# Asking for a head's projection weights one turn earlier, ahead of six casts in the same queue

### What does this kernel compute?

```python
for i in range(DEPTH):                        # DEPTH = 2
    xn = rms_norm(h, g_mix[i])
    mix = conformer_conv(xn, ...) if i == 0 else moba_attention(xn, ...)
    h = h + mix
    h = h + hier_moe(rms_norm(h, g_ffn[i]), ...)        # 16 experts, 2 per token
    h = h + sigmoid(rms_norm(h, g_ple[i]) @ ple_w_gate[i]) * (p[i] @ ple_w_proj[i])
```

```python
q, k, v = split(xn @ w_qkv)                   # per head: q = rms_norm(q), k = rms_norm(k)
# queries look at their own block of 256 keys (causal) and at up to 3 past blocks,
# chosen by q . mean(k of the block); ALiBi slopes are added; softmax; times v
out = concat_heads(probs @ v) @ w_o
```

### What does the change do?

In `pool_D` the block that loads head `hh + 2` is moved from the end of the loop body to its start. The wait and the three DMAs are the same; the loads stand ahead of the six casts of the same turn now (and ahead of the loads of `wo` in the last turn, where the condition is false).

```diff
             pool_load_head(1)
             n = 0
             for hh in range(NH):
+                if hh + 2 < NH:
+                    G.wait_ge(*pe_pj.at(hh, 'v', 3))
+                    pool_load_head(hh + 2)
                 if hh == NH - 1:
                     G.wait_ge(*pe_pj.at(NH - 1, 'v', 3))
                     for c in range(NC8):
...
                     G.wait_ge(*pe_pv.at(hh, work.index((jq, jq))))
                     cast(1, n // 3, n % 3)
                     n += 1
-                if hh + 2 < NH:
-                    G.wait_ge(*pe_pj.at(hh, 'v', 3))
-                    pool_load_head(hh + 2)
```

### What does the profiler show before the change?

The page is one execution under the profiler, slowest core; times in us unless marked ns, Lnnn a source line. Parts: engine busy times, 40 slices in busy tenths (PEclk is TensorE's granted clock), DMA queues, the critical chain, the costliest instruction groups (busy, mean ns, idle before and its releaser), DMA issues.

```text
span 2812.2 us, 35333 instructions; the slowest of 8 cores (2788.5 to 2812.2 us)
## 1 busy us (share of the span) xinstructions
PE 1964.1 (70%) x11760; PEld 1075.6 (38%) x11760; DVE 883.3 (31%) x1838; ACT 828.8 (29%) x1322; POOL 388.1 (14%) x469
## 2 busy tenths in 40 slices
PE   3999982932399983547776667666895459996366
PEld 1344430310155552323353445444651135553233
DVE  2321113432423321534332223222333433332343
ACT  2311015111122221334453344333522212221333
POOL 0010014111300012233000000000101120003133
PEclk9999995965699997667787788787897679998577
DMA  9899999994279987232044454455594039998433
GB/s 232 174 130 154 141 143 142 111 163 115 79 229 320 319 284 181 75 119 30 3 74 74 72 87 83 64 77 82 91 120 164 31 137 323 328 324 218 139 116 124
DMA packets 126128, 412.90 MB, mean 147 GB/s; under 512 B 34912, under 2 KB 34912, under 8 KB 101360
## 3 DMA queue, kind: packets, MB, share of 16 engines
q0 software_dynamic: 64544, 189.35, 41.0%
q1 hardware_dynamic: 60816, 220.07, 23.7%
q10 hardware_dynamic: 576, 1.05, 0.1%
HBM read 428.58 MB, written 205.78 MB: 226 GB/s over the span
## 4 chain that ended last, share of the span: by engine, by line
PE 58%; issue 18%; DMA 8%; DVE 6%; ACT 6%; POOL 2%; SPq 1%; ACTq 0%; another core or an unknown queue 0%; DVEq 0%; POOLq 0%
PE ps L880 12%; PE ps L562 8%; PE ps L892 6%; PE ps L1569 6%; PE ps L1446 4%; PE ps L550 4%; DMA wh<-w_qkv 3%; DMA gb<-ysd,slots 3%; PE ps L1594 2%; PE ps L1685 2%; PE ps L437 2%; PE ps L1428 2%; PE ps L1667 2%; PE ps L864 2%; PE ps L582 2%
## 5 line engine op out<-in xcount | busy, mean ns | idle before, releaser
L880 PE MATMUL ps<-xTT,ring 128*128 128x384 bf16 (+1 forms) x2304 | 358.0, 316 | 4.2 <-DVE xTT L1178 2.3
L1569 PE MATMUL ps<-xgD,wh 128*128 128x512 bf16 x512 | 169.0, 489 | 176.2 <-DMA wh<-w_qkv 93.4
L880 PEld LDWEIGHTS ps<-xTT,ring 128*128 128x128 bf16 x2304 | 216.2, 98 | 145.0 <-issue 10.9
L562 PE MATMUL ps<-glu,dg 128*128 128x512 bf16 x992 | 216.8, 381 | 6.3 <-DVE dg L652 6.3
L1751 ACT ACTIVATE pt<-ps,cst_s 128x512 bf16<-128x512 f32 (+1 forms) x288 | 182.1, 659 | 98.2 <-PE ps L1642 96.2
L1428 PE MATMUL ps<-cst_s,gb 128*128 128x128 f32 x256 | 62.1, 423 | 202.4 <-DVE gb L1489 202.4
L499 POOL DMA_DIRECT2D w<-w_moe x96 | 50.0, 521 | 1061.3 <-PE ps L1667 687.7
L437 PE MATMUL ps<-sq,ones_bf 128*128 128x512 bf16 x160 | 85.3, 561 | 143.6 <-ACT sq L454 80.9
L892 PE MATMUL ps<-ring,hdn 128*128 128x512 bf16 x800 | 181.5, 383 | 3.8 <-DVE hdn L1191 3.8
L454 ACT ACTIVATE sq<-h 128x512 bf16<-128x512 f32 x192 | 113.2, 623 | 228.1 <-PE ps L805 138.3
L1191 DVE TENSOR_TENSOR hdn<-ps,sgs 128x384 bf16<-128x384 f32 (+1 forms) x144 | 75.8, 528 | 307.3 <-PE ps L880 282.7
(11 more groups left out here) (215 smaller groups left out, 2739.4 us busy)
## 6 DMA issues: line engine op xcount, KB each, us to landing
w<-w_moe POOLq DMA_DIRECT2D x96, 1024.0 KB, 28.1
ring<-w SPq DMA_DIRECT2D x96, 1024.0 KB, 13.8
ysd<-ysb SPq DMA_DIRECT2D x96, 512.0 KB
xt<-xsd SPq DMA_DIRECT2D x32, 768.0 KB, 15.6
xsd<-zt SPq DMA_DIRECT2D x16, 1024.0 KB, 5.1
ysd<-zt SPq DMA_DIRECT2D x9, 1024.0 KB, 127.3
yT<-h SPq DMA_DIRECT2D x32, 256.0 KB, 2.3
h<-xT SPq DMA_DIRECT2D x28, 256.0 KB, 18.2
```

The source lines that it names most:

```text
L562: mm = T.matmul(PS[b][:], lhsT=dg[:, c % 2, j, :], rhs=glu[:, c, tt * TT + j:tt * TT + j + TT], start=j == 0, stop=j == 30)
L880: mm = T.matmul(PS[b][:, 0:n], lhsT=wsl(l, e, j, k, hc * 128, 128), rhs=xTT[:, e % 2, k, 0:n], start=k == 0, stop=k == NC8 - 1)
L1569: mm = T.matmul(PS[i][:], lhsT=wh[:, b, j, k, :], rhs=xgD[:, k, tts(tt)], start=k == 0, stop=k == NC8 - 1)
```

### What were the times without the change?

| | |
|---|---|
| time, median of 3 runs | 2814.63 us (2808.09 to 2821.88) |
| the profiled execution | 2813.22 us, span 2812.2 us (core 1, the slowest; cores from 2788.5 to 2812.2 us) |
| PE busy | 1964.1 us, 70% of the span |
| PE weight loads | 1075.6 us, 38% |
| DVE busy | 883.3 us, 31% |
| ACT busy | 828.8 us, 29% |
| POOL busy | 388.1 us, 14% |
| the DMA queue of POOL | 189.35 MB, 41.0% of 16 engines' span |
| mean granted clock of TensorE, by core | 0.817 to 0.826 |

### What did the forecast say?

Bound: PE's six waits for per-head weight loads in the attention stage. 91.5 us of wait plus 17.4 of clock, less 5.1 behind the first cast, gives 103.8; 2814.63 - 103.8 = 2711 us, range 2697 to 2733.

### Faster or slower?

Run time went down by 3.8%.

The changed kernel takes 2702.49 us (median; 2693.09 to 2720.59), the kernel before 2811.36 us in the same comparison: ratio (after over before) 0.9616, 95% interval 0.9557 to 0.9675, some 109 us less. The profiled execution took 2704.05 us, with core 3 the slowest (span 2702.9 us); before it was core 1.

What follows compares the result with a forecast made beforehand.

Steps and rivals of the forecast that it cites:

- The wait that goes: PE's six waits for the per-head weights `wh` before the projections of turns 1 to 6 vanish: 91.5 us gained.
- Turn 0 as a model: Turn n runs from head n's first score matmul to the next head's; turns 1 to 6 become 74.8 us: 103.8 gained.
- the 17.4 us for the clock ahead of the first cast: Turns 1 to 6, after the wait up to the first cast: PE's lower clock goes, 2.9 us a turn gained.
- the 5.1 us lost behind it: Turns 1 to 6 behind the first cast: 336.3 us become 6 x 56.9, a loss of 5.1 us.
- The first eight projection matmuls in about 1.9 us: Sign of being right, at the start of a turn's projections on PE; before the change turn 3 took 3.57 us.
- POOL's wait: POOL waits for head n's last value projection before the load; 15 us of slack before turn 0's first cast, cost 0.
- the casts, the DMA: Six casts in about 75 us instead of 92; DMA share in turns 1 to 6 rises to 0.63, cost 0.
- 1 (another wait in its place): Start of turns: `esl` and squares pile up on DVE, clock does not recover; 75.2 us gained, 2739 us; chance 0.07.
- 2 (the clock takes part): PE in turns 1 to 6 at granted clock 0.80, turns of 81.6 us; 63 us gained, 2752 us; chance 0.03.
- 3 (not ahead in time): Load backed up behind casts in their shared DMA queue, PE still waits; time as before, about 2813 us; chance 0.03.
- 4 (the lower clock throughout): PE in turns 1 to 6 at clock 0.50, turns of 121.6 us; 177 us lost, 2992 us; chance 0.02.
- The limit of 13/16 of the clock: Peak-current limit when several cores run dense matmuls; turns of 80.5 us, 69.6 us gained, 2745 us.

Runs made afterwards that it cites:

- the filled seam: Changed kernel plus 28 unread matmuls at the end of turns 0 to 6 (12 before the last product with v, 16 before the last transposes): 2684.5 us, ratio 0.9544.

### Why was the prediction right or wrong?

The time, 2702.49 us, lies in the range of 2697 to 2733 us, 8.5 us under the 2711 of the forecast.

**The wait that goes.** It went wholly, on all cores: 94.5 us of waits before in the mean of the cores (91.5 on core 1), none after. Time to a turn's first projection fell by 15.80 us a turn. Nothing took its place: `esl` on DVE costs PE 0.2 us in 8 of the 48 turns and nothing in the others, less than the 0.35 us that turn 0 had shown.

**Turn 0 as a model.** The sum came out, 106.4 us in the mean of the cores against 103.8 predicted, and the turns lie at 71.9 to 75.7 us, 74.5 on the mean, where I had 74.8. But the split under it was wrong in both terms. Ahead of the first cast I had 17.9 us a turn and 108.9 us gained; measured are 20.0 us (1.34 + 18.62) and 98.8 us gained. Behind the first cast I had 56.9 us and 5.1 us lost; measured are 54.5 us and 7.5 us gained. Put by the prediction's terms: the time up to the first projection gave 94.8 us, against 91.5 for the wait; the 17.4 us for the clock ahead of the first cast came to 4.0 us (6 x 0.67); and the 5.1 us lost behind it were 7.5 us gained. The last two errors nearly cancel, so that the sum came this close is luck. The step that failed is the one that took the clock of turn 0's start over into the six turns: turn 0 comes straight out of dense value projections, while every later turn comes out of the two short waits at its predecessor's end. "The first eight projection matmuls in about 1.9 us" held in 8 of 48 turns, and the first part was 20.0 us and not near 18. The run with the filled seam shows what stood in its place: with no lull the part takes 16.3 us, and then the start of turn 0 does carry over.

**Why they cancelled.** Turn 0 of core 1 was among the long ones: 74.8 us, while on the eight cores it ranges from 71.3 to 74.9, mean 72.7. I read the model from one core; its 56.9 us behind the cut were 1.7 us above that mean (55.2). The two long ones, 74.8 and 74.9 us on cores 1 and 6, ran at a granted clock of 0.89, the other six at 0.91 to 0.93: the turn taken as the model had lost some clock itself. Against the mean of turn 0, turns 1 to 6 of the changed kernel are 1.8 us longer each, and the seam accounts for that: the run that fills it has 72.2 us a turn.

**POOL's wait, the casts, the DMA.** The slack ahead of turn 0's first cast was 13.75 us where I had put 15. The DMA share in turns 1 to 6 is 0.55 to 0.70, around the 0.63 predicted, and nothing queued up behind it: turn 7 and the product with `wo` take 88.8 us, as before (88.7).

**The rivals.** 1 (another wait in its place) is out by the waits above. 2 (the clock takes part) has the right place and too large a price: 0.89 to 0.93 granted in the turns on core 3, not 0.80, and the part lost is the 13.7 us that the filled seam gives back. 3 (not ahead in time) and 4 (the lower clock throughout) are out: no wait is left, and the clock in the turns rose from 0.80 to around 0.9. The limit of 13/16 of the clock that the Trainium skill names, "TensorE: Matmul & The Clock Gate", section "Seeing it yourself", does not show in these turns: turn 3's first part runs at 1.00.

### What carries over to other kernels?

A load that shares a queue with bulk transfers has to be asked for ahead of them by its own landing and by the landing of what lies in front of it and of what is issued while it is under way; here a request between two casts took 20.3 us from first issue to last landing, 23.3 us at the longest, so some 23 us of lead would do, by estimate. A whole turn cost nothing, because the buffer was free that long. Where a loop has one pass that lacks the stall, that pass is a good model for the others, but take it over all cores, and look at what comes just ahead of it, as the clock with which it starts is inherited. Short waits at the seam of two passes can cost more behind them than they last (2.3 us a turn behind 1.7 us of waits here).

### What did the runs show of the hardware that was not expected?

Two waits of 0.76 and 0.95 us within the last 2 us of a turn are followed by the lower clock in most turns, at a price of 2.3 us a turn; 28 matmuls of no use in their place bring 13.7 us back in six turns. A small load issued right behind a 1 MB cast takes 14.0 us to land, 8.2 us with the cast behind it (medians, core 1 and core 2). In the runs with extra matmuls during the wait a request took 18.7 us (56 matmuls) and 17.3 us (90) from first issue to last landing on the mean of the cores, against 16.9 before; with 90 it was 11.8 to 20.7 us by core. Whether the matmuls slow the transfer at all was not tried.
